# Hybrid decoder layer on eight cores: row weight slots 1 to 7 loaded from ScalarE's queue, gate slots alone on SyncE's, and stick-breaking scans moved into the last attention unit

## Chip, cores and metric

The kernel runs on the 8 NeuronCores of one Trainium2 chip, one program for all. The metric is the device time of the slowest core, in microseconds (us). The cores exchange nothing, so each is slow or fast by itself, but all read their weights from HBM at the same time.

## What is computed

One decoder layer of width 1024 over 16 meta tokens and 1024 tokens. Cut to what matters here:

```python
proj = rmsnorm(h, norm_mix_g) @ w_in           # qa ka va qb kb vb ga gb, 1024 columns each
qa, ka = rope(qa), rope(ka)
a = softmax(qa ka^T)[head pair, 0] - lam * softmax(qa ka^T)[head pair, 1]
oa = rmsnorm(a @ va, subln_g) * (1 - lam_init)
# stick-breaking branch, z = qb kb^T / 8, strictly causal
log_a = log_sigmoid(z) + exclusive_reverse_cumsum(log_sigmoid(-z))
ob = exp(log_a) @ vb
merged = sigmoid(ga) * (oa @ w_out_a) + sigmoid(gb) * (ob @ w_out_b)
h = h + merged @ w_out
h = h + square(relu(rmsnorm(h, norm_mlp_g) @ w_up)) @ w_down
out = rmsnorm(h, norm_final_g)
```

## The kernel before

Each core owns 128 query rows (the partitions) and computes keys and values of all 1040 tokens for itself. Each float32 product is made of float32r matmuls on a high and a low part: ScalarE writes the high part (ACTIVATE Copy), VectorE subtracts it from the original to get the low part, and TensorE multiplies low by high, high by low and high by high.

**Attention, `stage_attend`.** It runs over 8 units `u`; a unit is one head pair of the first branch (A) and two heads of the second (B0, B1). A unit makes queries, keys (3 chunks for A, 3 for B) and values (9 tiles of tokens), then scores, masks, softmax or sigmoids. The stick-breaking weights come from `sigmoids` (ScalarE), `scan` (VectorE, a running product) and `take` (a multiplication by the shifted scan). Score tiles are transposed by TensorE (`turn`), split into high (`turned_high`, ScalarE L794) and low (`turned_low`, VectorE L1077) and multiplied with the values (`weigh`, called "values" in the tables; L665 to L670). A unit's B part is finished in the next unit, and that of the last unit during the gate stage.

**Gates.** After the last unit TensorE works through 16 gate slots (`gate_slot`, L555 to L557, 6 matmuls each). A gate slot is 512 KB of `w_in`. It is loaded into one of 5 raw buffers (`w_raw` 0 to 2, `rope`, `mask`), then split by ScalarE (L723) and VectorE (L1027) into a ring of 4. Its raw buffer comes free when its low part is done, its ring place when the gate slot 4 before has been multiplied. `GATE_ITEMS` says behind which gate slot the turns and the weighings of B0 and B1 stand; the rest of the order of ScalarE and VectorE is written out by hand in the loop over `n`.

**Finish, `stage_finish`.** 44 row slots of 1,024 KB (`w_out_b`, `w_out_a`, `w_out`, `w_up`, `w_down`), each 12 matmuls of 512 columns. Slots 0 and 1 go to `first_raw`, slots 2 to 7 to places in `hn_raw` that the token tiles have left; slots 2 to 5 come in pieces of 512 floats, 6 and 7 in pieces of 256 floats, a gate slot in pieces of 1,024 floats. Slots 0 and 1 are split already in `stage_attend` (`rows_high`, `rows_low`). From slot 8 on, the loads start when all gates are multiplied.

**Who issues the loads.** All of them stand on SyncE's queue, in program order, except two small ones. For the last stretch SyncE issues: gate slot 3; row slot 0 when A's scores of the last unit are done; row slots 2 and 3 when value tile 4 is done; gate slot 4; row slots 1, 4 and 5; gate slots 5 to 15, each when its raw buffer is free; row slots 6 and 7. The issuing engine waits on semaphores ahead of each of them, and what stands behind waits too.

Of the kernel before, what the change touches and what calls it, by code (L numbers as in the profile page):

```python
# [37 lines left out]
UNITS = 8  # L38
# [7 lines left out]
K_CHUNKS = [(0, 352), (352, 344), (696, 344)]  # L46
KEY_TILES = SEQ // P + 1
# [9 lines left out]
FIRST_GATE = UNITS * UNIT_SLOTS  # L57
# [12 lines left out]

WIDE = 4 * BANK
HN_GATES, HN_HIGH = 7, 8
EARLY_ROWS = ((2, 3), (4, 5), (6, 7))
RAW2, RING2 = 8, 4

HEADS = ("A0", "A1", "B0", "B1")
# [4 lines left out]

GATE_ITEMS = {
# [3 lines left out]
}  # L86
LAST_VALUES = 13


FIRST_PRODUCTS = [P_V, P_V + 1, P_V + 2, P_KA, P_KB, P_V + 3, P_KA + 1, P_KB + 1, P_Q, P_KA + 2, P_KB + 2, *range(P_V + 4, PRODUCTS)]  # L90
# [170 lines left out]
def stage_attend(nc, block, s, ps, a, hn_hi, hn_lo, outs, o_ssum, o_gain, tables_at, k_all, att, x_rows, minus_half, ident, rows, q_early, q_first):  # L261
# [156 lines left out]
    def _(sp):  # L418
# [51 lines left out]
        for u in range(1, UNITS):  # L470
# [9 lines left out]
            swap(u, 2)  # L480
            load_w(first + 7)
            load_w(first + 8)
        def load_row_slot(n):
            if n >= 2:
                sp.wait_ge(v_done, KEY_TILES * (UNITS - 1) + (5 if n < 6 else 7))
            sp.dma_start(rows.place(n), rows.weights(n, a)).then_inc(rows.sem(n), 16)
        
        load_w(FIRST_GATE + 3)
        sp.wait_ge(scored, 3 * (len(HEADS) * (UNITS - 1) + 2))
        load_row_slot(0)  # L490
        for n in EARLY_ROWS[0]:
            load_row_slot(n)
        load_w(FIRST_GATE + 4)
        sp.wait_ge(scored, 3 * len(HEADS) * UNITS)
        load_row_slot(1)
        for n in EARLY_ROWS[1]:
            load_row_slot(n)
        for n in range(FIRST_GATE + 5, N_SLOTS):
            load_w(n)
        for n in EARLY_ROWS[2]:  # L500
            load_row_slot(n)

    @block.tensor
    def _(pe):
# [196 lines left out]
    def _(act):  # L701
# [124 lines left out]
        def values_phase(u):  # L826

            exp(u, 1)
            values_high(u, 4)
            values_high(u, 5)  # L830
            sigmoids(u, "B0")
            if u == UNITS - 1:
                rows_high(0)
            values_high(u, 6)
            turned_high(u, "A", 0)
            values_high(u, 7)
            turned_high(u, "A", 1)
            sigmoids(u, "B1")
            values_high(u, 8)

        def rows_high(n):
            act.wait_ge(*rows.loaded(n))
# [102 lines left out]
        for u in range(2, UNITS):  # L945
            w, first = u - 1, UNIT_SLOTS * u
            turned_high(w, "A", 2)
            split(first + S_KA)
            split(first + S_KB)
            copy_queries(u)  # L950
            turned_high(w, "B0", 0)
            split(first + S_V)
            copy_keys(u, 0)
            turned_high(w, "B0", 1)
            split(first + S_V + 1)
            copy_keys(u, 1)
            turned_high(u, "q", 0)
            keys_a_high(u, 0)
            turned_high(w, "B0", 2)
            copy_keys(u, 2)  # L960
            split(first + UNIT_SLOTS)
            turned_high(w, "B1", 0)
            keys_a_high(u, 1)
            keys_b_high(u, 0)
            shift_b(w, 0)
            turned_high(w, "B1", 1)
            keys_b_high(u, 1)
            keys_a_high(u, 2)
            keys_b_high(u, 2)
            turned_high(w, "B1", 2)  # L970
            split(first + UNIT_SLOTS + 1)
            meta_shift(u)
            out_part(w)
            shift_b(w, 1)
            values_high(u, 0)
            values_high(u, 1)
            exp(u, 0)
            values_high(u, 2)
            values_high(u, 3)
            out_square(w)  # L980
            values_phase(u)

        w, first = UNITS - 1, FIRST_GATE
        turned_high(w, "A", 2)
# [2 lines left out]
        for n in range(N_SLOTS - FIRST_GATE):  # L987
            for kind, what, group in GATE_ITEMS.get(n, []):
                if kind == "turn":
                    turned_high(w, what, group)  # L990
            split(first + n + RING)
            if n == 5:
                ob_high(0)
            if n == 8:
                shift_b(w, 0)
            if n == 10:
                rows_high(1)
            if n == LAST_VALUES:
                out_part(w)
            if n == LAST_VALUES + 1:  # L1000
                shift_b(w, 1)
# [6 lines left out]
    def _(dve):  # L1008
# [140 lines left out]
        def values_phase(u):  # L1149
# [12 lines left out]
            turned_low(u, "A", 0)  # L1162
            values_low(u, 7)
            turned_low(u, "A", 1)
            if u == UNITS - 1:
                rows_low(0)
            values_low(u, 8)

        dve.memset(ones[:, :], 1.0).then_inc(zeroed, 1)
# [108 lines left out]
        for u in range(2, UNITS):  # L1278
# [35 lines left out]
            values_low(u, 1)  # L1314
            out_sum(w)
            sum_b(w, 1)
            values_phase(u)

        w, first = UNITS - 1, FIRST_GATE
        turned_low(w, "A", 2)  # L1320
        split(first + 2)
        split(first + 3)
        for n in range(N_SLOTS - FIRST_GATE):
            if n == 7:
                fold_b(w, 0)
            for kind, what, group in GATE_ITEMS.get(n, []):
                if kind == "turn":
                    turned_low(w, what, group)
            if n == 0:
                scan(w, "B1")  # L1330
            split(first + n + RING)
            if n == 6:
                ob_low(0)
            if n == 8:
                sum_b(w, 0)
            if n == LAST_VALUES:
                fold_b(w, 1)
# [7 lines left out]
    def _(pool):  # L1345
# [18 lines left out]
        for c in range(len(K_CHUNKS)):  # L1364
            times_sin(pool, 1, c)
        take(pool, 1, "B0")
        for u in range(2, UNITS + 1):
            if u < UNITS:
                rotate_queries(pool, u)
            take(pool, u - 1, "B1")  # L1370
            if u < UNITS:
                for c in range(len(K_CHUNKS)):
                    times_sin(pool, u, c)
                take(pool, u, "B0")

    return gate_done, gate_copied, masked, o_squared, t_lo_done
# [496 lines left out]
```

## Time and profile before

| | us |
|---|---|
| time, median of 3 runs (range) | 687.57 (687.37 to 688.8) |
| time of the profiled execution | 689.43 |
| its span on the slowest core (core 2) | 687.4 |
| spans of the eight cores | 682.3 to 687.4 |
| TensorE busy on core 2 | 661.7 (96%) |
| VectorE, ScalarE, GpSimd busy | 503.8, 393.7, 95.3 |

The profile shows one execution; times within it count from the first instruction of a core. The profiled execution's own time is 2.0 us longer than its longest span and 1.86 us longer than the median of the runs. A matmul's row shows when it starts and how long it is in the pipe; the step from one start to the next is what it costs.

### The profile page before, as it was taken

To read this page: it belongs to the slowest core of one execution; us is meant where nothing else is said; L and a number is where in the kernel's file an instruction comes from. 1 tells how busy PE (TensorE), PEld (TensorE's weight loads), DVE (VectorE), ACT (ScalarE), POOL (GpSimd) and SP (SyncE) were. 2 spreads that over 40 slices of the span, in tenths; PEclk is the share of its full clock that TensorE was granted. 3 is DMA by queue.
4 is the path that set the end of the run, shared out by engine and by line. 5 is a ranking of instruction groups with operands and counts; after the bars stand their busy time and mean duration, and the time that the engine had idled before them with its cause. 6 is when DMAs were issued, how large, how long until landed. Compare 5 with 4: busy or idle time off the path is not lost.

```text
span 687.4 us, 11427 instructions; the slowest of 8 cores (682.3 to 687.4 us)
## 1 busy us (share of the span) xinstructions
PE 661.7 (96%) x4504; PEld 627.4 (91%) x4504; DVE 503.8 (73%) x722; ACT 393.7 (57%) x608; POOL 95.3 (14%) x96
## 2 busy tenths in 40 slices
PE   3999999999999999999999999999997999999995
PEld 3999989999999999999999999999996877788884
DVE  4878887666756766575587667667767899999875
ACT  5664754654554546454554645555565786877763
POOL 2220010041014003301410150051011010000000
PEclk9999999999999999999999999999998999999998
DMA  8852223014202301220130023013269889999992
GB/s 257 271 153 72 62 62 123 2 35 133 81 1 83 103 32 31 80 106 1 51 134 32 5 88 124 1 38 118 92 221 330 245 291 314 332 312 312 327 295 81
DMA packets 41269, 93.38 MB, mean 136 GB/s; under 512 B 4720, under 2 KB 18032, under 8 KB 39680
## 3 DMA queue, kind: packets, MB, share of 16 engines
q1 hardware_dynamic: 41120, 92.56, 42.6%
q8 instruction: 36, 0.59, 0.4%
q14 instruction: 17, 0.14, 0.1%
q10 hardware_dynamic: 96, 0.09, 0.1%
HBM read 87.85 MB, written 0.52 MB: 129 GB/s over the span
## 4 chain that ended last, share of the span: by engine, by line
PE 72%; issue 19%; DMA 4%; DVE 2%; ACT 1%; POOL 1%; SPq 0%; POOLq 0%; ACTq 0%; DVEq 0%
PE banks L590 9%; PE banks L589 9%; PE banks L591 9%; PE banks L568 8%; PE banks L569 8%; PE banks L570 8%; PE banks L647 3%; PE banks L670 2%; DMA w_raw<-in_w_units 2%; PE banks L628 2%; PE banks L629 2%; PE banks L541 1%; PE banks L543 1%; PE banks L542 1%; PE banks L514 1%
## 5 line engine op out<-in xcount | busy, mean ns | idle before, releaser
L589 PE MATMUL banks<-w_lo,hn_hi 128*128 128x256 f32 (+1 forms) x520 | 147.5, 284 | 0.0
L590 PE MATMUL banks<-w_hi,hn_lo 128*128 128x256 f32 (+1 forms) x520 | 147.0, 283 | 0.0
L591 PE MATMUL banks<-w_hi,hn_hi 128*128 128x256 f32 (+1 forms) x520 | 146.9, 282 | 0.0
L568 PE MATMUL banks<-hn_hi,w_lo 128*128 128x344 f32 (+1 forms) x384 | 124.9, 325 | 0.0
L569 PE MATMUL banks<-hn_lo,w_hi 128*128 128x344 f32 (+1 forms) x384 | 123.2, 321 | 0.0
L570 PE MATMUL banks<-hn_hi,w_hi 128*128 128x344 f32 (+1 forms) x384 | 122.9, 320 | 0.0
L591 PEld LDWEIGHTS banks<-w_hi,hn_hi 128*128 128x128 f32 (+1 forms) x520 | 97.6, 188 | 0.5
L589 PEld LDWEIGHTS banks<-w_lo,hn_hi 128*128 128x128 f32 (+1 forms) x520 | 97.3, 187 | 0.6
L590 PEld LDWEIGHTS banks<-w_hi,hn_lo 128*128 128x128 f32 (+1 forms) x520 | 97.3, 187 | 0.4
L1027 DVE TENSOR_TENSOR w_lo<-w_raw,w_hi 128x1024 fp32r<-128x1024 f32 x56 | 69.5, 1242 | 8.1 <-ACT w_hi L723 7.6
L569 PEld LDWEIGHTS banks<-hn_lo,w_hi 128*128 128x128 f32 x384 | 72.3, 188 | 0.0
L568 PEld LDWEIGHTS banks<-hn_hi,w_lo 128*128 128x128 f32 x384 | 72.3, 188 | 0.0
L570 PEld LDWEIGHTS banks<-hn_hi,w_hi 128*128 128x128 f32 x384 | 72.2, 188 | 0.0
L1068 DVE TENSOR_TENSOR v<-banks,v 128x256 fp32r<-128x256 f32 (+1 forms) x65 | 27.1, 418 | 51.6 <-ACT v L781 51.5
L781 ACT ACTIVATE v<-banks 128x256 fp32r<-128x256 f32 (+1 forms) x65 | 24.4, 376 | 69.6 <-PE banks L591 69.6
L410 POOL TENSOR_TENSOR att<-att 128x1039 f32<-128x1039 f32 x14 | 29.2, 2087 | 246.0 <-DVE att L1117 246.0
L723 ACT ACTIVATE w_hi<-w_raw 128x1024 fp32r<-128x1024 f32 x56 | 58.6, 1060 | 7.3 <-DMA w_raw<-in_w_units 6.4
L1077 DVE TENSOR_TENSOR at<-banks,at 128x384 fp32r<-128x384 f32 x72 | 39.9, 555 | 24.1 <-ACT at L794 23.3
L794 ACT ACTIVATE at<-banks 128x384 fp32r<-128x384 f32 x72 | 35.4, 491 | 37.3 <-PE banks L647 37.0
L1666 DVE TENSOR_TENSOR f_lo<-hn_raw,f_hi 128x2048 fp32r<-128x2048 f32 x21 | 48.1, 2288 | 6.5 <-ACT f_hi L1590 6.3
L1117 DVE TENSOR_TENSOR_SCAN att<-att,ones 128x1040 f32<-128x1040 f32 x16 | 37.1, 2321 | 12.7 <-ACT att L809 12.7
L1590 ACT ACTIVATE f_hi<-hn_raw 128x2048 fp32r<-128x2048 f32 x21 | 40.2, 1917 | 10.6 <-DMA hn_raw<-in_w_rows 5.6
(240 smaller groups left out, 1447.5 us busy)
## 6 DMA issues: line engine op xcount, KB each, us to landing
hn_raw<-in_w_rows SPq DMA_DIRECT2D x31, 1024.0 KB, 12.5
w_raw<-in_w_units SPq DMA_DIRECT2D x58, 512.0 KB, 5.3
f_raw<-in_w_rows SPq DMA_DIRECT2D x10, 1024.0 KB, 13.3
att<-in_x SPq DMA_DIRECT2D x6, 512.0 KB, 11.5
rope<-rope SPq DMA_DIRECT2D x62, 43.0 KB, 1.9
first_raw<-in_w_rows SPq DMA_DIRECT2D x2, 1024.0 KB, 8.3
rope<-in_w_units SPq DMA_DIRECT2D x3, 512.0 KB, 6.3
mask<-in_w_units SPq DMA_DIRECT2D x3, 512.0 KB, 8.0
```

Of the source, the lines that this page charges most:

```text
L568: pe.matmul(out, lo(slot, k, P), x_hi, start=(k == 0), stop=False)
L569: pe.matmul(out, hi(slot, k, P), x_lo, start=False, stop=False)
L570: mm = pe.matmul(out, hi(slot, k, P), x_hi, start=False, stop=(k == KT - 1))
L589: pe.matmul(out, x_hi, lo(slot, k % 4, 2 * P), start=(k == 0), stop=False)
L590: pe.matmul(out, x_lo, hi(slot, k % 4, 2 * P), start=False, stop=False)
L591: mm = pe.matmul(out, x_hi, hi(slot, k % 4, 2 * P), start=False, stop=(k == KT - 1))
L723: act.activation(parts(n)[0], raw(n)[0], ACT.Copy).then_inc(w_hi_done, 1)
L1027: dve.tensor_tensor(parts(n)[1], raw(n)[0], parts(n)[0], ALU.subtract).then_inc(w_lo_done, 1)
L1077: dve.tensor_tensor(at[:, ring, 1, :], ps[:, T_BANK, 0:TILE_GROUP * P], at[:, ring, 0, :], ALU.subtract).then_inc(t_lo_done, 1)
L1117: dve.tensor_tensor_scan(r, r, ones[:, 0:1].broadcast_to([P, L]), 1.0, ALU.mult, ALU.mult).then_inc(scanned, 1)
L1590: act.activation(as_in(rows.place(n), high_part(n)), runs_of(rows.place(n)), ACT.Copy).then_inc(w_hi_done, 1)
L1666: dve.tensor_tensor(as_in(rows.place(n), low_part(n)), runs_of(rows.place(n)), as_in(rows.place(n), high_part(n)), ALU.subtract).then_inc( ...
```

## The change

SyncE's queue keeps row slot 0 and the gate slots. Gate slots 5 and 6 move ahead of row slot 0, to a place where they wait only for the low parts of gate slots 0 and 1. Row slots 1 to 7 are issued by ScalarE at places of its own program: 2 and 3 behind value tile 4 of the last unit, 1 behind the sigmoids of B1, 4 and 5 later in that unit, 6 and 7 behind the splits of gate slots 6 and 10 (`LATE_ROWS`). Their wait conditions are the same as before.

The last unit gets a phase of its own, `last_values_phase`: ScalarE makes the high part of row slot 0 right after the exponentials and both pairs of sigmoids before value tile 6; VectorE does both scans and both takes in that unit (before, B1's scan stood in the gate stage and both takes on GpSimd). In the gate stage the turns and weighings of B1 stand one gate slot earlier, `fold_b`, `shift_b` and `sum_b` of B0 one or two earlier, those of B1 one earlier.

```diff
-EARLY_ROWS = ((2, 3), (4, 5), (6, 7))
+LATE_ROWS = {2: 6, 6: 7}
...
-    6: [("values", "B0", 2)], 7: [("turn", "B1", 0)], 9: [("values", "B1", 0), ("turn", "B1", 1)],
-    11: [("values", "B1", 1), ("turn", "B1", 2)], 13: [("values", "B1", 2)],
+    6: [("values", "B0", 2), ("turn", "B1", 0)], 8: [("values", "B1", 0), ("turn", "B1", 1)],
+    10: [("values", "B1", 1), ("turn", "B1", 2)], 12: [("values", "B1", 2)],
 }
-LAST_VALUES = 13
+LAST_VALUES = 12
...
-        def load_row_slot(n):
-            if n >= 2:
-                sp.wait_ge(v_done, KEY_TILES * (UNITS - 1) + (5 if n < 6 else 7))
-            sp.dma_start(rows.place(n), rows.weights(n, a)).then_inc(rows.sem(n), 16)
-        
         load_w(FIRST_GATE + 3)
+        load_w(FIRST_GATE + 5)
+        load_w(FIRST_GATE + 6)
         sp.wait_ge(scored, 3 * (len(HEADS) * (UNITS - 1) + 2))
-        load_row_slot(0)
-        for n in EARLY_ROWS[0]:
-            load_row_slot(n)
+        sp.dma_start(rows.place(0), rows.weights(0, a)).then_inc(rows.sem(0), 16)
         load_w(FIRST_GATE + 4)
-        sp.wait_ge(scored, 3 * len(HEADS) * UNITS)
-        load_row_slot(1)
-        for n in EARLY_ROWS[1]:
-            load_row_slot(n)
-        for n in range(FIRST_GATE + 5, N_SLOTS):
+        for n in range(FIRST_GATE + 7, N_SLOTS):
             load_w(n)
-        for n in EARLY_ROWS[2]:
-            load_row_slot(n)
...
+        def last_values_phase(u):
+
+            exp(u, 1)
+            rows_high(0)
+            values_high(u, 4)
+            load_row_slot(2)
+            load_row_slot(3)
+            sigmoids(u, "B0")
+            values_high(u, 5)
+            sigmoids(u, "B1")
+            load_row_slot(1)
+            values_high(u, 6)
+            turned_high(u, "A", 0)
+            load_row_slot(4)
+            values_high(u, 7)
+            turned_high(u, "A", 1)
+            values_high(u, 8)
+            load_row_slot(5)
+
+        def load_row_slot(n):
+            if n >= 2:
+                act.wait_ge(v_done, KEY_TILES * (UNITS - 1) + (5 if n < 6 else 7))
+            else:
+                act.wait_ge(scored, 3 * len(HEADS) * UNITS)
+            act.dma_start(rows.place(n), rows.weights(n, a)).then_inc(rows.sem(n), 16)
...
             split(first + n + RING)
+            if n in LATE_ROWS:
+                load_row_slot(LATE_ROWS[n])
...
+        def last_values_phase(u):
+
+            add_mask(u, "A1")
+            row_max(u, 1)
+            values_low(u, 2)
+            values_low(u, 3)
+            add_mask(u, "B0")
+            mix(u)
+            values_low(u, 4)
+            rows_low(0)
+            add_mask(u, "B1")
+            values_low(u, 5)
+            scan(u, "B0")
+            take(dve, u, "B0")
+            values_low(u, 6)
+            turned_low(u, "A", 0)
+            scan(u, "B1")
+            values_low(u, 7)
+            turned_low(u, "A", 1)
+            take(dve, u, "B1")
+            values_low(u, 8)
...
-            if n == 0:
-                scan(w, "B1")
             split(first + n + RING)
```

How the issues stand on SyncE's queue, from gate slots 1 and 2 of `w_in` on (raw buffers by name; `hn_raw` and `first_raw` are row slots), before (-) and after (+):

```order
 L433 DMA w_raw<-in_w_units 128x1024 x2
 L433 DMA rope<-in_w_units 128x1024
-L486 DMA first_raw<-in_w_rows 128x2048
-L486 DMA hn_raw<-in_w_rows 128x4x512 x2
+L433 DMA w_raw<-in_w_units 128x1024 x2
+L487 DMA first_raw<-in_w_rows 128x2048
 L433 DMA mask<-in_w_units 128x1024
-L486 DMA first_raw<-in_w_rows 128x2048
-L486 DMA hn_raw<-in_w_rows 128x4x512 x2
-L433 DMA w_raw<-in_w_units 128x1024 x3
+L433 DMA w_raw<-in_w_units 128x1024
 L433 DMA rope<-in_w_units 128x1024
```

Gate slots 5 and 6 are now ahead of every row slot, and gate slot 7 has one row slot ahead of it on this queue instead of six.

ScalarE in the changed kernel, from the sigmoids of B1 in the last unit to the split of gate slot 2 (L770 is a value tile's high part, L783 a turned tile's, L712 a gate slot's):

```order
L798 ACTIVATE att<-att 128x1040
L852 DMA first_raw<-in_w_rows 128x2048
L770 ACTIVATE v<-banks 128x4x64
L783 ACTIVATE at<-banks 128x384
L852 DMA hn_raw<-in_w_rows 128x4x512
L770 ACTIVATE v<-banks 128x4x64
L783 ACTIVATE at<-banks 128x384
L770 ACTIVATE v<-banks 128x4x64
L852 DMA hn_raw<-in_w_rows 128x4x512
L783 ACTIVATE at<-banks 128x384
L712 ACTIVATE w_hi<-w_raw 128x1024
```

The two turned tiles of A and the three value tiles here had no load between them before.

VectorE before, from the scan of B0 to the last turned tile of A in the unit (L1135 is `rows_low(0)`):

```order
L1117 SCALAR_TENSOR_TENSOR att<-att,ones 128x1040
L1068 TENSOR_TENSOR v<-banks,v 128x4x64
L1077 TENSOR_TENSOR at<-banks,at 128x384
L1068 TENSOR_TENSOR v<-banks,v 128x4x64
L1077 TENSOR_TENSOR at<-banks,at 128x384
L1135 TENSOR_TENSOR k_stack<-first_raw,table_high 128x2048
L1068 TENSOR_TENSOR v<-banks,v 128x4x64
L1077 TENSOR_TENSOR at<-banks,at 128x384
```

and the same stretch in the changed kernel (L1133 a scan, L410 a take, L1084 a value tile, L1093 a turned tile):

```order
L1133 SCALAR_TENSOR_TENSOR att<-att,ones 128x1040
L410 TENSOR_TENSOR att<-att 128x1039
L1084 TENSOR_TENSOR v<-banks,v 128x4x64
L1093 TENSOR_TENSOR at<-banks,at 128x384
L1133 SCALAR_TENSOR_TENSOR att<-att,ones 128x1040
L1084 TENSOR_TENSOR v<-banks,v 128x4x64
L1093 TENSOR_TENSOR at<-banks,at 128x384
L410 TENSOR_TENSOR att<-att 128x1039
L1084 TENSOR_TENSOR v<-banks,v 128x4x64
L1093 TENSOR_TENSOR at<-banks,at 128x384
```

`rows_low(0)` has gone ahead of the first scan; a second scan and two takes have come in.

## Rows read from the trace of the kernel before

**Rows 1.** The page's first line.

```profile
span 687.4 us, 11427 instructions; the slowest of 8 cores (682.3 to 687.4 us)
```

**Rows 2.** Timeline of TensorE, core 2, gate stage: start, duration, line, releaser.

```profile
519.95 0.52 PE L670 MATMUL banks<-at,v 128*128 128x256 f32 x3
...
527.52 1.01 PE L670 MATMUL banks<-at,v 128*128 128x256 f32 x3 [3.58 <-DVE at L1077]
...
533.63 0.51 PE L670 MATMUL banks<-at,v 128*128 128x256 f32 x3
...
538.45 0.52 PE L670 MATMUL banks<-at,v 128*128 128x256 f32 x3
...
541.89 0.53 PE L670 MATMUL banks<-at,v 128*128 128x256 f32 x3
```

**Rows 3.** The chain that ended last, core 2: start, duration, what.

```profile
507.92 16.74 DMA w_raw<-in_w_units
524.68 1.06 ACT w_hi L723
525.77 1.23 DVE w_lo L1027
527.00 0.48 DVE at L1077
```

**Rows 4.** Stretches, core 2: length, TensorE busy, granted clock, DMA share, GB/s.

```profile
525.00:530.00 5.00, 2.48 (x9) 0.62 1.01 347
```

**Rows 5.** Timeline of SyncE's queue, core 2.

```profile
500.25 1.34 SPq L486 DMA_DIRECT2D hn_raw<-in_w_rows  x2
...
507.92 9.65 SPq L433 DMA_DIRECT2D w_raw<-in_w_units  x3
...
536.61 1.26 SPq L486 DMA_DIRECT2D hn_raw<-in_w_rows  x2
```

**Rows 6.** Issues of DMAs from 526 to 545, core 2: count, size, us to landing.

```profile
w_raw<-in_w_units SPq DMA_DIRECT2D x4, 512.0 KB, 6.3
```

**Rows 7.** DMA from 503.5 to 547.7 on core 2: volume, then two stretches (as Rows 4).

```profile
DMA packets 6061, 13.67 MB, mean 309 GB/s; under 512 B 304, under 2 KB 2352, under 8 KB 5929
...
503.50:530.00 26.50, 22.79 (x151) 0.93 0.99 329
530.00:547.70 17.70, 17.70 (x83) 0.91 0.95 280
```

**Rows 8.** Issuing instructions by line: ns min/median/max, first and last start.

```profile
L433 SPq DMA_DIRECT2D w_raw<-in_w_units x7: 327/328/4922, 507.9 to 536.2; - x7
...
L415 ACTq DMA_DIRECT2D rope<-rope x2: 590/700/811, 57.3 to 57.9; - x2
...
L1484 SPq DMA_DIRECT2D hn_raw<-in_w_rows x25: 539/546/8866, 553.7 to 652.5; - x25
```

**Rows 9.** Spans of cores 1 and 2, and each one's first load after its gates.

```profile
core 1: 682.3 us, clock 0.993
core 2: 687.4 us, clock 0.992
...
543.43 0.81 SPq L1484 DMA_DIRECT2D f_raw<-in_w_rows  x2
...
548.62 0.81 SPq L1484 DMA_DIRECT2D f_raw<-in_w_rows  x2
```

**Rows 10.** VectorE and TensorE in the last unit, and the sources of take and scan, core 2.

```profile
L410 DVE TENSOR_TENSOR att<-att x2: 1231/1232/1234, 81.4 to 90.0; 128x1039 f32<-128x1039 f32 x2
...
507.01 2.32 DVE L1117 TENSOR_TENSOR_SCAN att<-att,ones 128x1040 f32<-128x1040 f32 x1 [1.79 <-ACT att L809]
...
511.89 0.42 DVE L1068 TENSOR_TENSOR v<-banks,v 128x256 fp32r<-128x256 f32 x1 [1.78 <-ACT v L781]
...
513.73 0.49 PE L647 MATMUL banks<-ident,att 128*128 128x128 f32 x3
```

**Rows 11.** A stretch ahead of the row slots, core 2, all engines (DMA share and GB/s last).

```profile
480.00:500.00 20.00, 20.00 (x159) 19.95 (x158) 14.34 (x30) 10.07 (x21) 0.00 (x0) 1.00 0.23 79
```

More of the change, by code:

```diff
@@ L831, in values_phase @@
             sigmoids(u, "B0")
-            if u == UNITS - 1:
-                rows_high(0)
             values_high(u, 6)
@@ L980, in _ @@
             out_square(w)
-            values_phase(u)
+            if u < UNITS - 1:
+                values_phase(u)
+        last_values_phase(UNITS - 1)
         w, first = UNITS - 1, FIRST_GATE
@@ L991, in _ @@
             split(first + n + RING)
+            if n in LATE_ROWS:
+                load_row_slot(LATE_ROWS[n])
             if n == 5:
                 ob_high(0)
-            if n == 8:
+            if n == 6:
                 shift_b(w, 0)
-            if n == 10:
+            if n == LAST_VALUES:
                 rows_high(1)
-            if n == LAST_VALUES:
                 out_part(w)
@@ L1164, in values_phase @@
             turned_low(u, "A", 1)
-            if u == UNITS - 1:
-                rows_low(0)
+            values_low(u, 8)
[18 more added lines that the diff above has]
+            take(dve, u, "B1")
             values_low(u, 8)
@@ L1316, in _ @@
             sum_b(w, 1)
-            values_phase(u)
+            if u < UNITS - 1:
+                values_phase(u)
+        last_values_phase(UNITS - 1)
         w, first = UNITS - 1, FIRST_GATE
@@ L1323, in _ @@
         for n in range(N_SLOTS - FIRST_GATE):
-            if n == 7:
+            if n == 6:
                 fold_b(w, 0)
@@ L1333, in _ @@
                 ob_low(0)
-            if n == 8:
+            if n == 7:
                 sum_b(w, 0)
@@ L1366, in _ @@
         take(pool, 1, "B0")
-        for u in range(2, UNITS + 1):
-            if u < UNITS:
-                rotate_queries(pool, u)
+        for u in range(2, UNITS):
+            rotate_queries(pool, u)
             take(pool, u - 1, "B1")
-            if u < UNITS:
-                for c in range(len(K_CHUNKS)):
-                    times_sin(pool, u, c)
+            for c in range(len(K_CHUNKS)):
+                times_sin(pool, u, c)
+            if u < UNITS - 1:
                 take(pool, u, "B0")
```

## Prediction, made before the changed kernel ran

> **What bounds the kernel now.** I first took the page: TensorE is busy for all but some 26 us of the 687.4 us span of core 2, the slowest core [rows 1], so a change that leaves its matmuls alone can win only where it waits or runs at a lower clock. The timeline of the gate stage shows one such place [rows 2]. The weighing of B0's first group starts at 519.95, that of its second group at 527.52, after 3.58 us of idleness put down to a turned tile's low part, and the third at 533.63. Undisturbed, two gate slots with a turn and a weighing take 3.44 us, the step from 538.45 to 541.89. Two such steps are 6.88 us; they took 13.68. So the place costs core 2 **6.80 us**: the wait, a short gap before it, and a slower clock behind it. The stretches show that clock: 0.62 granted from 525 to 530, a mixture of the 2.4 and the 1.2 GHz level, after TensorE had stood idle [rows 4].
>
> The chain of waits names the cause [rows 3]. A gate slot's load (number 5) is issued at 507.92 and lands 16.74 us later, at 524.66; ScalarE's split, VectorE's split and the low part of B0's second group follow one another, because ScalarE and VectorE work in program order and have gate slot 5 ahead of that tile. SyncE's timeline shows why it is late [rows 5]: row slots 2 and 3 leave at 500.25, then gate slot 4 and row slots 1, 4 and 5, and only then gate slot 5, although its raw buffer is free by then (by the program's order, gate slot 0 is split in the middle of the unit). It queues behind six slots, less what has landed.
>
> Is this stall worth its full size at the end? Cores 1 and 2 answer. Core 1 leaves its gates at 543.43 and core 2 at 548.62; the rest lasts 138.9 and 138.8 us [rows 9]. The finish follows the exit of the gates one for one, even 5 us earlier.
>
> **The change, part by part.** *Gate slots 5 and 6 early.* They now wait only for the low parts of gate slots 0 and 1, which stand in the middle of the unit's program, and the DMA engines are lightly used there: a share of 0.23 from 480 to 500 [rows 11]. The wait of 3.58 us goes and the clock has no reason to fall: -6.80 us on core 2. Nothing earlier moves.
>
> *The new issues on ScalarE.* Seven of them. SyncE needed 1.34 us for two row slots [rows 5], ScalarE's own two small ones took 0.59 and 0.81 each [rows 8], so at 0.7 us about 4.9 us in all, spread by my count from 500 to 531. In the last unit ScalarE's waits for value tiles cover them; in the gate stage the two late issues push turned tiles by 0.7 us each, against a slack that I count as about 1 us. I take 0, with 0.7 as the upper bound; what would be late next is B1's turned tile, and TensorE waits for that.
>
> *Scans and takes in the last unit.* VectorE's scan of B0 started at 507.01; with `rows_low(0)` and the sigmoids moved it can start at about 506.3, my count. From there to the end of A's second turned tile stand two scans of 2.32, one take of 1.23, two value tiles of 0.42 [rows 10] and two turned tiles of about 0.5 [rows 3]: 7.7 us, less some 0.4 since instructions overlap at their ends. That ends at 513.6. TensorE's third turn of A needs it and started at 513.73 [rows 10]. The cover is gone: I take +0.2, between 0 and 0.7. The scan that leaves the gate stage (2.32 us of VectorE) is hidden there by the wait for slot 5 and wins nothing by itself. B1's weighings one slot earlier cost nothing on TensorE, and the last fold and `rows_low(1)` keep their distance to the gates' end.
>
> *Gate slots 7 to 15 beside the row slots.* This is the open price. Gate slots come at one per 1.72 us (3.44 for two), 305 GB/s, and the DMA engines gave core 2 329 GB/s up to 530 and 280 after it, 309 over the whole stretch [rows 7]. Row slots 6 and 7 used to leave at 536.61, behind the last gate slot [rows 5]; now they leave at about 523 and 530, by my count, and compete. Gate slot 15 was multiplied from 547.1 on, a step of 3.44 and a half one behind 541.89 [rows 2]; without the stall it is 540.3, and it must have landed by 537.9, as its two splits take 1.06 and 1.23 [rows 3]. By then row slots 1 to 5 and ten gate slots must be through, 10.5 MB from 503.5 on: 535.4 at 329 GB/s, 537.4 at 309. So there is room for 0.2 to 0.8 MB of row slots 6 and 7. How two queues share is not in this trace. If they take turns piece by piece, a piece of 1,024 floats of a gate slot goes against one of 256 floats, and the row slots get a fifth: some 0.8 MB in the 12 us. Then slot 15 lands between 537.8 and 540.0. I take 1.0 us late, with 0 and 2.1 as ends. The 6.3 us that gate slots took to land with no row slot beside them [rows 6] fit that: issue to use is 10 us now, of which the splits take 2.4.
>
> The Trainium skill, page "DMA: Bandwidth & Descriptors", section "Queues, rings and completion order", states that each DMA engine goes round-robin between the queues that have work, packet by packet. By that rule, the likeliest sharing is the one above. The same page's "Issuing engines are not separate DMA queues" speaks against the change: transfers of all issuers interleave on the same 16 engines and a second issuer saves only issue time. Taken alone it would make the sum that of the first rival below.
>
> **The sum:** -6.8 + 0.2 + 1.0 = -5.6 us on core 2. The other cores had smaller losses but also started their gates earlier, and undisturbed they would all end before core 2. On its own terms the profiled execution goes from 689.43 to 683.8; it stands 1.86 us above the median, so I set the change against 687.57: **682.0 us**. With every price at its better end it is 680.8, at its worse 684.3.
>
> **Rivals.** *Bandwidth instead of the stall.* If row slots 6 and 7 go through whole ahead of later gate slots, 12.6 MB must be through before slot 15: it lands at 541.8 at 329 GB/s and 544.2 at 309, 3.9 to 6.3 us late. For it: DMA share is 0.95 to 0.99 through the whole stretch [rows 7], and the late gate slots are exactly those issued beside rows 6 and 7. Against it: SyncE asks for only one gate slot at a time, and the row pieces are a quarter as long. With 0.2 for the scans the gain is 0.3 to 2.7: 684.9 to 687.3, in the middle 686.1.
>
> *ScalarE blocked in an issue (slower).* SyncE's issue of gate slot 5 lasted 4.92 us and one in the finish 8.87 [rows 8]: with some 5 MB unfinished an issue does not return. If row slot 7's issue at gate slot 6 finds row slots 5 and 6 still in flight and lasts 8.9 us, ScalarE stands, and behind it gate slot 11's split and B1's second turned tile. TensorE waits about 8 us, and the clock falls as after the old wait, which cost 6.80 in all for 3.58 idle, so some 3.2 more. That is +11 against -6.6: 692. It decides from a block of about 6 us on. Against it: ScalarE's queue then holds 2 to 3 MB by my count, half of what stopped SyncE.
>
> *The load is not what matters.* If slots 5 and 6 landed late in their new place too, the time would be 687.6. The low DMA share there [rows 11] speaks against it.
>
> **Chances.** My forecast 0.60, within 680.3 (0.5 for the runs' spread) to 684.3; the bandwidth rival 0.23; the blocked issue 0.12; the third 0.05. This kernel's measurement tells 0.2%, 1.4 us, from no change. Faster than 686.2: all of the forecast and most of the bandwidth rival, 0.80. Same: its rest and the third, 0.08. Slower: 0.12. The range for 8 in 10 runs from 680.3 to 687.0.
>
> **What would show it.** Right: no wait of TensorE over 1.5 us between 515 and 545; gate slot 5's load issued near 483 to 487 and landed before 495; clock 1.0 throughout the gates; the first finish load near 543 on the slowest core. The scan step: a wait of a few tenths before A's third turn, released by VectorE. The sharing step: times to landing of gate slots 9 to 15 of 6 to 8 us; the bandwidth rival would show 9 or more, and TensorE waits at the weighings of B1. The blocked issue: an issue on ScalarE of several us. The prediction fails if the late row slots get more than their fifth, or if a small new wait brings the clock down again.

## The result, and the profile after

The changed kernel took 686.87 us (median of 20 runs) beside 688.54 us for the kernel before in the same measurement: a ratio of 0.9978, 95% interval 0.9971 to 0.9985, so 0.22% or 1.5 us faster. The forecast was 5.6 us faster. The direction was right and the size was not. In some executions the cores of one die ran at a lower granted clock and took some per cent longer; ratios leave these out, and e1 below, where nearly all were such, has two times without a ratio and means over its six other cores.

The profiled execution took 687.76 us, 1.67 less than that of before. The page's first line answers to [rows 1]:

```profile
span 685.9 us, 11427 instructions; the slowest of 8 cores (680.4 to 685.9 us)
```

The spans of cores 1 and 2, and then the first load that each issues after its gates, answer to [rows 9]:

```profile
core 1: 680.4 us, clock 0.998
core 2: 685.9 us, clock 0.995
...
540.89 0.80 SPq L1519 DMA_DIRECT2D f_raw<-in_w_rows  x2
...
546.29 0.80 SPq L1519 DMA_DIRECT2D f_raw<-in_w_rows  x2
```

Core 2 leaves its gates 2.33 us earlier than before (548.62), not 5.6. Its timeline of TensorE in the gates (start, duration, line, what ended the idle time), which answers to [rows 2]:

```profile
514.65 0.39 PE L544 MATMUL banks<-w_lo,hq_hi 128*128 128x512 f32 x1
...
519.84 0.52 PE L659 MATMUL banks<-at,v 128*128 128x256 f32 x3
...
523.27 0.52 PE L659 MATMUL banks<-at,v 128*128 128x256 f32 x3
...
528.67 0.62 PE L659 MATMUL banks<-at,v 128*128 128x256 f32 x3 [1.80 <-DVE at L1093]
...
533.81 0.52 PE L659 MATMUL banks<-at,v 128*128 128x256 f32 x3
...
540.68 0.52 PE L659 MATMUL banks<-at,v 128*128 128x256 f32 x3
...
544.59 0.50 PE L544 MATMUL banks<-w_lo,hq_hi 128*128 128x512 f32 x1 [0.63 <-DVE w_lo L1043]
...
546.10 0.39 PE L1592 MATMUL banks<-k_stack,ob 128*128 128x512 f32 x1
...
549.50 0.50 PE L1592 MATMUL banks<-k_stack,ob 128*128 128x512 f32 x1 [0.45 <-DVE ob L1157]
```

The old stall is gone: from the first to the second weighing it is 3.43 us instead of 7.57. In its place stand three new losses. The step to the third weighing (B0's last) takes 5.40 instead of 3.44 (1.96 lost); the next takes 5.14 (1.70 lost, at a lower clock); and gate slot 15 comes late (0.63 idle, 0.96 lost up to the first matmul of the finish, by the undisturbed stage shown below). That is 4.6 us in the gates, and a wait of 0.45 at the start of the finish comes on top. The stretches show the clock behind the wait (the third number from the end), as in [rows 4]:

```profile
525.00:530.00 5.00, 3.20 (x16) 2.53 (x15) 2.92 (x3) 3.79 (x5) 0.00 (x0) 0.92 1.01 339
530.00:535.00 5.00, 5.00 (x21) 4.09 (x21) 4.83 (x7) 4.14 (x8) 0.00 (x0) 0.74 1.03 339
```

ScalarE's timeline names what was late (its waits for loads), and SyncE's shows when these loads were issued:

```profile
525.83 1.06 ACT L712 ACTIVATE w_hi<-w_raw 128x1024 fp32r<-128x1024 f32 x1 [3.67 <-DMA w_raw<-in_w_units]
...
532.75 1.06 ACT L712 ACTIVATE w_hi<-w_raw 128x1024 fp32r<-128x1024 f32 x1 [0.43 <-DMA w_raw<-in_w_units]
...
542.21 1.06 ACT L712 ACTIVATE w_hi<-w_raw 128x1024 fp32r<-128x1024 f32 x1 [1.30 <-DMA w_raw<-in_w_units]
```

```profile
482.95 4.18 SPq L433 DMA_DIRECT2D w_raw<-in_w_units  x2
...
517.19 0.33 SPq L433 DMA_DIRECT2D w_raw<-in_w_units  x1
...
521.14 7.36 SPq L433 DMA_DIRECT2D w_raw<-in_w_units  x3
...
533.35 0.33 SPq L433 DMA_DIRECT2D w_raw<-in_w_units  x1
```

ScalarE's rows are gate slots 7, 11 and 15. Slot 7 was issued at 517.19 and was there at 525.8; slot 15 is the last row of SyncE. Of the gate slots issued from 517 to 534, each buffer's median took 8.4 to 8.8 us to land (single ones 7.5 to 9.6), where [rows 6] had 6.3; the two row slots issued in that time (6 and 7, the line of `hn_raw`) took 21.2 and 14.1, in the middle 17.7:

```profile
w_raw<-in_w_units SPq DMA_DIRECT2D x5, 512.0 KB, 8.8
hn_raw<-in_w_rows ACTq DMA_DIRECT2D x2, 1024.0 KB, 17.7
rope<-in_w_units SPq DMA_DIRECT2D x2, 512.0 KB, 8.4
mask<-in_w_units SPq DMA_DIRECT2D x2, 512.0 KB, 8.7
```

How do two queues share? Queue q1 carries what SyncE issues, q10 what ScalarE issues (packets, MB, share of the 16 engines). Core 2 in two stretches, 525 to 530 and then 520 to 542:

```profile
q1 hardware_dynamic: 365, 1.34, 71.9%
q10 hardware_dynamic: 339, 0.35, 29.4%
...
q1 hardware_dynamic: 1296, 4.72, 60.6%
q10 hardware_dynamic: 2163, 2.47, 38.6%
```

While both moved they went packet for packet, 365 against 339, and the row slots got a fifth of the bytes. Over the 22 us they got a third: 2.47 MB, of which 0.56 MB up to 523 is the rest of row slot 5; from 525 to 542 it is a third as well, 1.90 of 5.51 MB. One stretch shows a reason. SyncE's row of 7.36 us covers gate slots 10, 11 and 12, issued at 521.14, 523.45 and 528.17: the wait has delayed the split that frees slot 12's buffer, so 4.7 us lie between the last two. From 530 to 533 slots 12, 13 and 14 are issued but move few packets yet, slot 11 is nearly through, and ScalarE's queue takes what is left:

```profile
q10 hardware_dynamic: 594, 0.60, 65.8%
q1 hardware_dynamic: 123, 0.43, 38.7%
```

So a wait can feed itself: a late gate slot delays the buffers, the row slots move up in the gap, and the next gate slots meet them. No run measures what this step alone costs.

### The profile page after: what moved, and what is told of

It reads as the page before. It is cut to its first block, busy times and chain, and to the rows that moved or that the text cites. A ratio compares the mean times of both kernels' runs of the same rounds, so it can differ in the third digit from the quotient of the medians.

```text
span 685.9 us, 11427 instructions; the slowest of 8 cores (680.4 to 685.9 us)
## 1 busy us (share of the span) xinstructions
PE 660.9 (96%) x4504; PEld 626.2 (91%) x4504; DVE 506.7 (74%) x724; ACT 393.6 (57%) x608; POOL 89.8 (13%) x94
## 4 chain that ended last, share of the span: by engine, by line
PE 70%; issue 20%; DMA 4%; DVE 3%; ACT 1%; POOL 1%; SPq 0%; POOLq 0%; ACTq 0%; DVEq 0%
PE banks L579 9%; PE banks L578 9%; PE banks L580 9%; PE banks L558 8%; PE banks L557 8%; PE banks L559 8%; PE banks L636 3%; PE banks L617 2%; PE banks L618 2%; PE banks L659 2%; DMA mask<-in_w_units 1%; DMA w_raw<-in_w_units 1%; PE banks L530 1%; PE banks L532 1%; PE banks L531 1%
## 5 line engine op out<-in xcount | busy, mean ns | idle before, releaser
L770 ACT ACTIVATE v<-banks 128x256 fp32r<-128x256 f32 (+1 forms) x65 | 24.5, 376 | 68.3 <-PE banks L580 68.3
L1084 DVE TENSOR_TENSOR v<-banks,v 128x256 fp32r<-128x256 f32 (+1 forms) x65 | 27.1, 417 | 48.0 <-ACT v L770 47.9
L712 ACT ACTIVATE w_hi<-w_raw 128x1024 fp32r<-128x1024 f32 x56 | 58.6, 1060 | 6.3 <-DMA w_raw<-in_w_units 5.9
L1093 DVE TENSOR_TENSOR at<-banks,at 128x384 fp32r<-128x384 f32 x72 | 40.0, 555 | 24.1 <-ACT at L783 23.3
L783 ACT ACTIVATE at<-banks 128x384 fp32r<-128x384 f32 x72 | 35.4, 491 | 38.2 <-PE banks L636 37.7
L410 POOL TENSOR_TENSOR att<-att 128x1039 f32<-128x1039 f32 x12 | 24.3, 2023 | 203.1 <-DVE att L1133 203.1
L1133 DVE TENSOR_TENSOR_SCAN att<-att,ones 128x1040 f32<-128x1040 f32 x16 | 37.1, 2320 | 10.9 <-ACT att L798 10.8
## 6 DMA issues: line engine op xcount, KB each, us to landing
hn_raw<-in_w_rows SPq DMA_DIRECT2D x25, 1024.0 KB, 13.5
```

The source lines that it names most:

```text
L712: act.activation(parts(n)[0], raw(n)[0], ACT.Copy).then_inc(w_hi_done, 1)
L1093: dve.tensor_tensor(at[:, ring, 1, :], ps[:, T_BANK, 0:TILE_GROUP * P], at[:, ring, 0, :], ALU.subtract).then_inc(t_lo_done, 1)
L1133: dve.tensor_tensor_scan(r, r, ones[:, 0:1].broadcast_to([P, L]), 1.0, ALU.mult, ALU.mult).then_inc(scanned, 1)
```

## Experiments

For comparison I take three numbers from each profile. The *gate stage* runs from TensorE's first matmul of gate slot 0 to its first matmul of the finish, the *tail* from there to the end of the core; both as means of the eight cores. The landing time is the mean from issue to landing of gate slots 10 to 15 on all cores. The ratio is to the kernel before, run on the same chip.

| kernel | time, us | ratio (95%) | gates | tail | landing 10 to 15 |
|---|---|---|---|---|---|
| before | | 1 | 32.67 | 139.21 | 6.1 |
| changed | 686.87 | 0.9978 (0.9971 to 0.9985) | 30.42 | 139.70 | 8.6 |
| e1: gate slots 5, 6 early alone | 685.66, 685.97 | | 30.07 | 139.31 | 6.1 |
| e2: scans part alone | 688.07 | 0.9993 (0.9984 to 1.0002) | 32.62 | 139.18 | |
| e3: row slots 6, 7 last | 684.53 | 0.9939 (0.9925 to 0.9952) | 27.64 | 139.92 | 6.2 |
| e4: row slots 4 to 7 late | 687.26 | 0.9979 (0.9969 to 0.9988) | 28.28 | 141.85 | 6.6 |
| e5: row slots 6, 7 at gates 9, 10 | 683.26 | 0.9927 (0.9915 to 0.9939) | 27.57 | 139.16 | 6.3 |
| e6: 6, 7 on SyncE's queue | 689.76 | 1.0017 (1.0008 to 1.0027) | 33.26 | 139.95 | 10.3 |
| e7: all loads on SyncE | 683.70 | 0.9930 (0.9917 to 0.9944) | 28.12 | 139.19 | 6.1 |
| e9: row slot 7 alone late | 685.72 | 0.9953 (0.9938 to 0.9967) | 29.55 | 139.38 | 8.3 |
| e10: row slots 5, 6, 7 late | 682.81 | 0.9909 (0.9891 to 0.9927) | 27.09 | 139.94 | 6.1 |
| e11: e1 with the take on VectorE | 685.41 | 0.9949 (0.9932 to 0.9965) | 29.82 | 139.44 | |

**e1, gate slots 5 and 6 early, nothing else.**

```diff
         load_w(FIRST_GATE + 3)
+        load_w(FIRST_GATE + 5)
+        load_w(FIRST_GATE + 6)
...
-        for n in range(FIRST_GATE + 5, N_SLOTS):
+        for n in range(FIRST_GATE + 7, N_SLOTS):
```

> The kernel before with gate slots 5 and 6 alone moved ahead of row slot 0; every load stays on SyncE's queue, scans and tables as before. Theory 1 (row slots 4 to 7 take the DMA engines from the gate slots): on one queue gate slot 7 stands behind row slots 1, 4 and 5, which by volume (5.8 MB from 500 on at 330 GB/s) are through by 518, so it lands 5 to 6 us after its issue near 517; gate slots 8 to 15 have no row slot beside them and land in 6 to 7 us. No wait of TensorE over 0.5 us in the gates, core 2 leaves them near 542, time 681.5 to 683.5, 4 to 6 us under before and faster than the changed kernel. Theory 2 (five raw buffers are too few whatever runs beside them, since a gate slot is issued only when the one five before is split): gate slot 7 lands in 8 to 9 us here too, TensorE waits 1.5 to 2 us and the clock falls; time 686 to 687, as the changed kernel.

Neither theory foresaw what came: a wait of 1.7 us at the same place, B0's second weighing, on all eight cores, though gate slot 7 landed in 6.0 to 7.6 us on the six. TensorE, VectorE and GpSimd of core 2 show it:

```profile
524.12 0.62 PE L672 MATMUL banks<-at,v 128*128 128x256 f32 x3 [1.72 <-DVE at L1079]
...
517.20 2.32 DVE L1119 TENSOR_TENSOR_SCAN att<-att,ones 128x1040 f32<-128x1040 f32 x1
519.43 1.20 DVE L1029 TENSOR_TENSOR w_lo<-mask,w_hi 128x1024 fp32r<-128x1024 f32 x1
520.54 3.05 DVE L1029 TENSOR_TENSOR w_lo<-w_raw,w_hi 128x1024 fp32r<-128x1024 f32 x1
523.52 0.55 DVE L1079 TENSOR_TENSOR at<-banks,at 128x384 fp32r<-128x384 f32 x1
...
519.60 2.92 POOL L410 TENSOR_TENSOR att<-att 128x1039 f32<-128x1039 f32 x1 [9.70 <-DVE att L1119]
```

B1's scan stands in the gate stage here, and the second split behind it takes 3.05 us instead of 1.22 beside GpSimd's take. In the kernel before, scan and take lay inside the old stall. That the scan's 2.32 us belong to the price is read from VectorE's order; no run moves the scan alone.

**e2, the scans part alone**, all loads as before.

```diff
-LAST_VALUES = 13
+LAST_VALUES = 12
...
-            values_phase(u)
+            if u < UNITS - 1:
+                values_phase(u)
+        last_values_phase(UNITS - 1)
```

> The kernel before with the other part of the change alone: scans and takes inside the last unit on VectorE, the sigmoids and row slot 0's high part earlier, B1's turns and weighings one gate slot earlier, folds and shifts with them. All loads on SyncE in the order of before. Theories 1 and 2 both: the stall at gate slot 5 stays, 3 to 4 us of TensorE waiting and the slower clock; time within 0.7 us of before. Theory 3 (the reordering of scans and folds costs several us, and that is where the gain went): 3 us or more slower than before.

Within the measurement of before; TensorE waits 1.9 to 4.3 us at the old place on every core. Theory 3 is out.

**e3, row slots 6 and 7 behind the last gate slot; e4, row slots 4 and 5 later too.**

```diff
-LATE_ROWS = {2: 6, 6: 7}
+LATE_ROWS = {11: 6, 12: 7}                 # e3
+LATE_ROWS = {7: 4, 8: 5, 11: 6, 12: 7}     # e4, without load_row_slot(4) and (5) in the last unit
```

> The changed kernel with row slots 6 and 7 issued behind the splits of gate slot 15 and after, instead of gate slots 6 and 10. Theory 1: gate slots 9 to 15 land in 6 to 7.5 us instead of 7.5 to 9.6, and the wait for gate slot 15 (0.63 us) goes; gate slot 7, issued before row slot 6, still lands late (8 us, beside row slots 4 and 5) and its wait of 1.8 us with the clock loss of 1.7 us stays; time 0.5 to 1.5 us under the changed kernel. Theory 2: landings stay at 8 to 9 us, time within 0.3 us of the changed kernel.

> The changed kernel with row slots 4 and 5 issued behind the splits of gate slots 11 and 12, and 6 and 7 behind that of gate slot 15 and after. Theory 1: gate slot 7 lands in 5 to 6.5 us, no wait of TensorE over 0.5 us in the gates, clock 1.0, core 2 leaves the gates 4 to 4.5 us earlier (near 542), time 681.5 to 683 if the finish does not run short of row slots. Theory 2: gate slot 7 lands in over 8 us though only row slot 1 runs beside it, the wait stays, time as the changed kernel. If the finish runs short, TensorE waits there for a split of row slots 8 to 15, and the gain is given back.

e3 is 0.39% faster than the changed kernel, 2.7 us where theory 1 had said 0.5 to 1.5: with landings back at 6.2 us, not only the wait at gate slot 15 went. The waits of a core add up to 0 to 1.8 us, in the changed kernel to 1.1 to 3.5. Three cores had none, the longest single one was 1.2 us. In e4 gate slots 7 to 9 landed in 4.9 us on average (7.0 in the changed kernel), so theory 2 is out; but gate slot 15 now met row slots 4 and 5 (7.9 to 8.9 us to land on the six cores where TensorE waits 1.0 to 2.0 for it) and the tail grew by 2.2 us against the changed kernel, as the third case had it: too much was left to load after the gates. TensorE's waits in the finish on core 4 (us in total, times, longest):

```profile
PE banks L1560 <- DVE f_merged L1729: 2.3, 1, 2.3
PE banks L1590 <- issue: 1.2, 1, 1.2
PE banks L1590 <- DVE ob L1155: 1.1, 1, 1.1
```

**e5, row slots 6 and 7 soon after the issue of gate slot 15** (533.55 and 534.81 after 530.40 on core 2): `LATE_ROWS = {9: 6, 10: 7}`.

> The changed kernel with row slots 6 and 7 issued at gate slots 9 and 10 (some 532 and 534), two places earlier than in the run with both last, right behind the issue of gate slot 15. If row slots cost only what they take from gate slots in flight: gate slots 14 and 15 land perhaps 1 us later than there, still without a wait of TensorE over 0.5 us, and the idle stretch of the DMA engines between 535 and 540 is filled; exit of the gates as there (541 on average), the finish 0.3 to 1 us shorter on the cores that waited in it; time 683.5 to 684.5. If the landing of the last gate slots is as tight as the steady step of 1.72 us says (five buffers, 8.6 us less 2.4 for the splits, so 6.2 us), gate slot 15 comes 0.5 to 1 us late and the time is 684.5 to 685.5.

The first case: by its ratio 5.0 us faster than before, the tail back at 139.16. Mainly gate slot 7 still comes late: where it landed in 7.1 us or more, five cores of eight, TensorE waits 0.4 to 0.9 in all.

**e6, the same two row slots at the same places in time, but on SyncE's queue.**

```diff
         for n in range(FIRST_GATE + 7, N_SLOTS):
             load_w(n)
+            if n - FIRST_GATE in LATE_ROWS:     # {9: 6, 13: 7}
+                row = LATE_ROWS[n - FIRST_GATE]
+                sp.wait_ge(v_done, KEY_TILES * (UNITS - 1) + 7)
+                sp.dma_start(rows.place(row), rows.weights(row, a)).then_inc(rows.sem(row), 16)
...
-            if n in LATE_ROWS:
-                load_row_slot(LATE_ROWS[n])
```

> The changed kernel with row slots 6 and 7 issued by SyncE between gate slots 9 and 10 and between 13 and 14, the places in time that they have on ScalarE. One queue instead of two. If all that counts is the volume put ahead of gate slot 15 (12.6 MB in either case), the gates last as long as in the changed kernel within 0.7 us and the time is 686 to 687.5, but the waits stand elsewhere: gate slot 10 takes the whole megabyte at once and lands in 9 to 11 us. If sharing by turns protected the gate slots (a piece of 4 KB against one of 1 KB), one queue is worse: over 1 us slower than the changed kernel. If the second queue harms because it takes all when the gate slots' queue is empty for a moment, one queue is over 1 us faster.

The second case: 0.39% slower than the changed kernel. Gate slots 10 and 14, each right behind a row slot, took 9.7 to 11.8 and 12.1 to 13.5 us to land: in one queue a gate slot waits for the whole megabyte ahead of it; in two it takes turns. The turns are a real protection, only too weak a one. TensorE of core 2, gate slots this time:

```profile
533.15 0.50 PE L548 MATMUL banks<-w_lo,hq_hi 128*128 128x512 f32 x1 [1.61 <-DVE w_lo L1045]
...
543.36 0.50 PE L548 MATMUL banks<-w_lo,hq_hi 128*128 128x512 f32 x1 [2.11 <-DVE w_lo L1045]
```

**e7, both parts of the change, but no load on ScalarE's queue**: e2 with e1's edit.

> Scans part and gate slots 5 and 6 early, and every row slot on SyncE as before (1, 4 and 5 behind gate slot 4; 6 and 7 behind gate slot 15): the changed kernel without ScalarE's queue. If the loss of the changed kernel is row slots 6 and 7 beside the gate slots, this one has none of it: no wait of over 0.5 us in the gates, gate stage 27 to 28 us on all cores, time within 0.7 us of the run with row slots 6 and 7 last (684.5). If ScalarE's queue by itself is worth something, it is over 1 us slower than that run.

The time is that of the first case: 683.70, the same as e5 within the intervals. Order, not queue, carries the gain. But the waits did not all go. Gate slots 7 to 9 pay for standing behind row slots 1, 4 and 5 (7.6 us to land, 7.0 in e5), and four cores wait 0.9 to 2.5 us at B0's third weighing.

**e8, e1 again.**

> The same kernel as the run with only gate slots 5 and 6 early, once more, since that one gave no interval. Its first profile showed a wait of 1.7 us at B0's second weighing on every core, behind B1's scan on VectorE (2.32 us) and a split of 3.05 us that ran beside GpSimd's take. If that cost is the scans part's whole worth once the stall is gone: the same wait again on every core, gate stage 30 to 30.5 us, time 685 to 686, 2 to 3 us slower than the kernel with the scans part and all loads on SyncE.

The same wait of 1.7 on every core, the same 3.05 us split. On the cores compared (4 to 7) the gates took 30.3 us; against 28.1 in e7 that puts the worth of the scans part, once the stall is gone, at about 2 us.

**e9, one megabyte instead of two; e10, three row slots late.**

```diff
-LATE_ROWS = {2: 6, 6: 7}
+LATE_ROWS = {2: 6, 10: 7}              # e9
+LATE_ROWS = {8: 5, 9: 6, 10: 7}        # e10, without load_row_slot(5) in the last unit
```

> The changed kernel with row slot 7 alone issued late (at gate slot 10); row slot 6 stays where the change puts it. Both late saved 3.5 us against the changed kernel. If the loss goes with the bytes put beside the gate slots: one megabyte instead of two, gate stage 28.5 to 29.5 us on average of the cores (30.4 in the changed kernel, 27.6 with both late), time 684.5 to 685.5. If only row slot 7 mattered, since it is beside the last gate slots with nothing behind to catch up: as with both late, 683.3. If only row slot 6: 686.5.

> The fastest kernel so far (row slots 6 and 7 at gate slots 9 and 10) with row slot 5 late too, at gate slot 8. Gate slot 7 then has only row slot 4 beside it: it lands 1 to 2 us earlier and the last waits in the gates (0.4 to 0.9 us on five cores) go; but 1 MB more is moved after the gates, when the finish's own loads begin. If the gates decide: 0.3 to 0.6 us faster, 682.7 to 683. If the finish's start is as tight as in the run with row slots 4 to 7 late (tail 141.8 us instead of 139), it gives back 0.5 to 1.5 us: 683.5 to 684.5.

e9 falls between: half of e5's gain over the changed kernel in the time (0.25 of 0.51%), a third of it in the gate stage. Time and gates lie just above the ranges of the first case, and landings are 8.3 us, nearly those of the changed kernel (8.6) with half the bytes. So the loss does not simply go with the bytes: row slot 6, in flight for most of the stage, costs more of the gates than row slot 7. e10 is the fastest kernel of the study, 0.91% under before (its interval overlaps that of e5). Gate slot 7 lands in 3.4 to 5.2 us there, and seven of its cores go through the gates without a wait; this is the undisturbed stage, core 2, first matmul, last weighing and first matmul of the finish, then the stretch between with its clock, DMA share and GB/s:

```profile
513.71 0.39 PE L544 MATMUL banks<-w_lo,hq_hi 128*128 128x512 f32 x1
...
536.11 0.52 PE L659 MATMUL banks<-at,v 128*128 128x256 f32 x3
...
540.57 0.40 PE L1591 MATMUL banks<-k_stack,ob 128*128 128x512 f32 x1
```

```profile
513.71:540.57 26.86, 26.86 (x140) 22.88 (x139) 23.35 (x28) 22.16 (x29) 0.00 (x0) 1.00 0.95 298
```

Its tail is 0.8 us longer than that of e5, so the mean core gains nothing. But the slowest one counts: without the waits the spans lie between 678.7 and 680.9 us, in e5 between 677.8 and 681.8.

**e11, e1 with B1's take on VectorE.**

```diff
             if n == 0:
                 scan(w, "B1")
+                take(dve, w, "B1")
...
-            take(pool, u - 1, "B1")
+            if u < UNITS:
+                take(pool, u - 1, "B1")
```

> The kernel with only gate slots 5 and 6 early, and B1's take moved from GpSimd to VectorE, right behind B1's scan in the gate stage. There TensorE waited 1.7 us at B0's second weighing on every core, behind the scan of 2.32 us and a split of VectorE that took 3.05 us beside GpSimd's take instead of 1.22. If the two engines block each other (1.83 us lost) VectorE has 2.32 + 1.23 = 3.55 us more than its splits and turned tiles, not 4.15: no split over 1.3 us, and the wait falls from 1.7 to about 1.1 us. If the long split has another cause, it stays at 3 us and the wait grows by 1.2 us to 2.9.

No long split is left; all of them take 1.22 us, right behind scan and take:

```profile
516.77 2.31 DVE L1119 TENSOR_TENSOR_SCAN att<-att,ones 128x1040 f32<-128x1040 f32 x1
519.12 1.24 DVE L410 TENSOR_TENSOR att<-att 128x1039 f32<-128x1039 f32 x1
520.28 1.22 DVE L1029 TENSOR_TENSOR w_lo<-mask,w_hi 128x1024 fp32r<-128x1024 f32 x1
521.42 1.22 DVE L1029 TENSOR_TENSOR w_lo<-w_raw,w_hi 128x1024 fp32r<-128x1024 f32 x1
...
521.64 0.47 PE L557 MATMUL banks<-w_lo,hq_hi 128*128 128x512 f32 x1 [1.42 <-DVE w_lo L1029]
```

The wait fell to 1.4, not 1.1, and moved: it now stands at a gate slot (the last row, TensorE), since the take has pushed that slot's split too.

## Why the prediction missed

**Gate slots 5 and 6 early, -6.80: right.** They landed at 488.5 and 490.7, and no run with the early loads and the scans part shows the old stall. The size holds too: core 2's gate stage before was 33.66 us (514.77 to 548.43), the undisturbed one is 26.86, a difference of 6.80.

**Issues on ScalarE, 0: right.** They took 0.36 to 0.66 us each on core 2, and TensorE waited for none of them. The blocked issue did not come about.

**Scans and takes, +0.2: right, but half the story.** VectorE was through with A's second turned tile at 513.04 and TensorE did not wait, so the price was 0. The prediction said that B1's scan wins nothing by leaving the gate stage, since the wait for slot 5 hides it there. e2 bears that out. But the same change takes the wait away, and then scan and take cost 1.7 us of waiting (e1). The scans part alone is worth nothing that can be measured (e2) and the early loads alone shorten the gates by 2.6 us (e1); together they shorten them by 4.6 and, by the ratio, the time by 4.8 (e7).

**Gate slots 7 to 15 beside the row slots, +1.0 with ends 0 and 2.1: this is the step that failed.** On core 2 it measured 4.6 us in the gates and about 0.8 in the tail (139.76 against 138.98), above the bound. With these the sum is -6.8 + 4.6 + 0.8 = -1.4, and core 2's span fell by 1.5. Over the eight cores the changed kernel has 2.9 us more of gates and 0.5 more of tail than e5. The sharing while both queues moved was as forecast, packet for packet; the volume was not. By the landing of gate slot 15 row slots 6 and 7 had moved 1.9 MB on core 2 and 1.5 to 2.0 on the others, where the prediction had 0.8: more than their fifth (a third from 525 to 542), which it had named as a way to fail.

The kind of account was wrong too. It summed bytes up to one date, the landing of gate slot 15, with some slack to spend. But a gate slot is issued only when the one five before it is split, so what counts is how long each one takes. Gate slots come at one per 1.72 us, and at gate slot 7 e5 shows waits from a landing time of 7.1 us on; with hardly a row slot beside them slots 10 to 15 take 6.1 to 6.3, with row slots 6 and 7 beside them 8.6. There was one microsecond of room, and they took two and a half more.

On core 2 the waits began at gate slot 7, eight slots ahead of the one that was looked at. It landed late behind row slots 4 and 5, which the account had in its sum but not in its order; row slot 6 had hardly begun (11 packets on ScalarE's queue from 523 to 525). That wait of 1.80 us was followed by a lower clock (0.74 granted from 530 to 535), which the prediction also named and did not price; the two losses there are 3.7 of core 2's 4.6 us. Part of that is the luck of one execution: e3 and e5 leave row slots 4 and 5 where they were, and there gate slot 7 of core 2 landed in 6.7 and 7.7 us instead of 8.6. On the other seven cores of the changed kernel it landed in 5.4 to 7.2, and most of their waits stand at later slots, beside row slots 6 and 7. So the mean over the cores, not core 2, says what these two cost.

**The rival "bandwidth instead of the stall" is the nearest to what came.** It gave 684.9 to 687.3, with 686.1 in the middle, and had 0.23. Its volume was nearly right: 1.5 to 2.0 of the 2.1 MB moved before gate slot 15 landed, and row slot 7 landed 2.1 to 2.9 us behind it. Its order, whole row slots ahead of gate slots, was not: they took turns. Its sign, landings of 9 us or more, was met only in part (7.5 to 9.6 on core 2), and the wait that it placed at B1's weighings stood at one of B0's on core 2; core 3's, of 2.64 us, stood at B1's second.

The rule from the Trainium skill, page "DMA: Bandwidth & Descriptors", section "Queues, rings and completion order", that an engine goes round-robin between queues packet by packet, agrees with the trace while both queues moved: 365 packets against 339. What it says of "Issuing engines are not separate DMA queues", that a second issuer saves only issue time, is borne out by e7 against e5 where the transfers do not meet, and not by e6 against the changed kernel, where they do: there the measurement gives 2.7 us in favour of the second queue.

With the row slots moved off the gate slots most of the rest of the sum stands. Without the term of 1.0 it is -6.6, which gives 681.0; on 687.57 us e5's ratio gives 682.6 and e10's 681.3. That e5 comes close to the forecast of 682.0 itself is no support for it, since that number holds the price of a sharing that e5 avoids.

## What to carry to other kernels

When loads are issued as buffers come free, price a competitor by the landing time of each load against the time that the ring of buffers allows, not by the volume due at a date. Put transfers that nobody waits for behind the last load that somebody waits for, and not much later: here one megabyte issued some 14 us earlier cost 1.8 us (row slot 6, e9 against e5), and four megabytes pushed back cost 2 us in the next stage (e4). Before taking a stall away, list what it has been hiding on the other engines; moving that is part of the same change.

## What the runs showed of the hardware

*A busy queue delays the start of another.* Gate slots 7, 8 and 9 were issued at 517.19, 518.33 and 520.00, but from 517 to 521 core 2 moved packets of one queue only:

```profile
q10 hardware_dynamic: 693, 1.39, 102.0%
```

Counted from the packets, gate slot 7's first one came 2.2 to 3.9 us after its issue on the eight cores, with row slots 4 and 5 in flight on ScalarE's queue. In e4, with neither of them in flight, it came after 0.9 to 1.4, and in e10, with row slot 4 alone still in flight, after 0.9 to 1.2. So of the longer landing a good part lies before the first packet, and it took more than one row slot of backlog to cause it; why the packets wait there these runs don't tell.

*VectorE and GpSimd block each other.* A split of two SBUF operands took 3.05 us beside GpSimd's take on all eight cores of e1, and no split of e11 took more than 1.23 us. The Trainium skill, page "SBUF — State Buffer", section "SBUF: two separate sides", says that an instruction of VectorE with two SBUF inputs and one of GpSimd hold their shared ports one at a time, for the whole instruction; the traces of e1 and e11 agree.

*The same wait does not always bring the clock down.* In the changed kernel 1.80 us of idleness were followed by a stretch at 0.74 and 1.70 us lost. Core 6 of e7 waited 1.76 us at the same weighing, and the clock stayed at 1.00 throughout:

```profile
527.00 0.62 PE L672 MATMUL banks<-at,v 128*128 128x256 f32 x3 [1.76 <-DVE at L1092]
```

```profile
525.00:530.00 5.00, 3.24 (x18) 2.62 (x17) 4.64 (x6) 4.98 (x9) 0.00 (x0) 1.00 0.87 273
530.00:535.00 5.00, 5.00 (x30) 4.33 (x29) 4.88 (x7) 3.82 (x6) 0.00 (x0) 1.00 0.94 284
```

What tells the two apart stays open here. The five cores of e5 that waited 0.9 us or less stayed at 1.00 as well.
